# Score products without block masks contract over 64 rows, the two heads of a pair in the two row halves of TensorE

### What is the reference?

```python
def one_chunk(args):                     # q_c: 8 queries, kb, vb: keys and values by blocks of 256
    own = (ci * QC) // BLK
    gate = einsum('bhqd,bhnd->bhqn', q_c, k_mean)
    gate = where(blk_ids < own, gate, -inf)
    gval, gidx = lax.top_k(gate, topk)   # topk = 3
    s_sel = einsum('bhqd,bhqkld->bhqkl', q_c, kb[gidx]) + bias[t5_bucket(rel_sel)]
    s_sel = where(isfinite(gval), s_sel, -inf)
    s_own = einsum('bhqd,bhld->bhql', q_c, kb[own]) + bias[t5_bucket(rel_own)]
    s_own = where(rel_own >= 0, s_own, -inf)
    p = softmax(concatenate([s_sel, s_own]))
    return einsum(p_sel, vb[gidx]) + einsum(p_own, vb[own])
```

### What was edited?

A score product runs over rows 0 to 63 (even head) or 64 to 127 (odd head) alone in all steps with T < 2, and for T >= 2 in the steps of the last 256 keys of the block, which need no mask (kt >= 4T + 2). With that the mask rows need no clearing, and the semaphore for it goes. The loop over a step's two heads, with the changed line:

```diff
-                        elif g >= nblk:
-                            e.wait_ge(qz_s, 2 * (g // nblk))
...
                     for par in range(2):
                         k = begin(e, ("sc", st, par))
-                        keys = (kst[par] if T >= 2 else Kt[:, pr, :])[:, kt * 128:(kt + 1) * 128]
-                        e.matmul(ps[k][:, lo:TB], lhsT=keys, rhs=Qa[par][:, pr, lo:TB], start=True, stop=True).then_inc(full[k], 1)
+                        keys = kst[par] if T >= 2 else Kt[:, pr, :]
+                        rw = slice(0, 128) if T >= 2 and kt < 4 * T + 2 else slice(64 * par, 64 * par + 64)
+                        e.matmul(ps[k][:, lo:TB], lhsT=keys[rw, kt * 128:(kt + 1) * 128], rhs=Qa[par][rw, pr, lo:TB], start=True, stop=True).then_inc(full[k], 1)
...
                     e.memset(kn2r[:], 0.0).then_inc(seq0, 1)
-                    if b:
-                        e.wait_ge(pv_s, plan.steps_before[b * nblk] * 2)
-                        e.memset(Qa[0][64:128, :, :], 0.0).then_inc(qz_s, 1)
-                        e.memset(Qa[1][0:64, :, :], 0.0).then_inc(qz_s, 1)
```

More of the change, by code:

```diff
@@ L747, in build_nc @@
         mt_s = sem("mask_rows_even")
-        qz_s = sem("mask_rows_cleared")
         hot_in = sem("block_rows_in")
```

### What did one profiled run look like?

One profiled execution on the slowest core, in us unless ns is written; L12 is line 12 of the kernel. 1 busy time (PEld: TensorE's weight loads), 2 busy tenths in 40 slices (PEclk: granted clock), 3 DMA queues, 4 the chain that ended last, 5 costly groups with the idle time before them and its releaser, 6 DMA issues.

```text
span 3662.1 us, 70548 instructions; the slowest of 8 cores (3644.0 to 3662.1 us)
## 1 busy us (share of the span) xinstructions
PE 3410.0 (93%) x21814; PEld 1691.5 (46%) x21814; DVE 1693.7 (46%) x3882; ACT 2032.4 (55%) x4014; POOL 155.7 (4%) x290
## 2 busy tenths in 40 slices
PE   4767889999999999999999999999999999998988
PEld 2333444444445444444445445444445545444433
DVE  1333634636363543636454453735555463734322
ACT  1456565666456565666456565666546466664211
POOL 1000000010000010010000000010000000010000
PEclk9877899999999999999999999999999999999999
DMA  9999756445555555545554654545464544634544
GB/s 235 226 165 172 138 142 184 143 122 168 157 177 157 173 144 165 145 142 162 162 185 132 191 142 148 165 136 166 142 204 135 189 142 136 185 107 137 166 141 135
DMA packets 484818, 582.31 MB, mean 159 GB/s; under 512 B 16527, under 2 KB 449103, under 8 KB 484468
## 3 DMA queue, kind: packets, MB, share of 16 engines
q1 hardware_dynamic: 434132, 517.05, 46.4%
q0 software_dynamic: 37856, 48.16, 8.7%
q10 hardware_dynamic: 12480, 12.58, 1.3%
HBM read 553.54 MB, written 61.87 MB: 168 GB/s over the span
## 4 chain that ended last, share of the span: by engine, by line
PE 82%; DMA 7%; ACT 4%; issue 3%; DVE 3%; ACTq 0%; DVEq 0%; POOL 0%; SPq 0%; POOLq 0%
PE ps L1079 24%; PE ps L1033 21%; PE ps L1019 8%; PE ps L1042 8%; PE ps L1189 6%; PE ps L1065 5%; PE ps L1201 4%; DMA s_wslot<-wb 2%; DMA s_arena<-w_ada 2%; PE ps L1007 2%; DMA s_wslot<-wb_in 2%; ACT s_on L1388 1%; DMA s_hT<-s_Kt 1%; ACT s_Pt L1409 1%; DVE s_ro L1579 1%
## 5 line engine op out<-in xcount | busy, mean ns | idle before, releaser
L1409 ACT ACTIVATE s_Pt<-ps,s_nbias 128x512 bf16<-128x512 f32 (+3 forms) x1280 | 729.4, 621 | 555.3 <-PE ps L1189 477.1
L1033 PE MATMUL ps<-s_hT,s_wslot 128*128 128x512 bf16 x4096 | 981.6, 382 | 55.4 <-DMA s_wslot<-wb 38.5
L1079 PE MATMUL ps<-s_wslot,s_arena 128*128 128x512 bf16 x4096 | 935.2, 379 | 0.0
L1033 PEld LDWEIGHTS ps<-s_hT,s_wslot 128*128 128x128 bf16 x4096 | 371.6, 98 | 451.5 <-issue 86.5
L1079 PEld LDWEIGHTS ps<-s_wslot,s_arena 128*128 128x128 bf16 x4096 | 380.0, 98 | 409.5
L1688 DVE TENSOR_TENSOR s_arena<-s_arena 128x512 bf16<-128x512 bf16 x512 | 217.5, 425 | 608.5 <-ACT s_arena L1419 600.6
L1419 ACT ACTIVATE s_arena<-ps 128x512 bf16<-128x512 f32 x448 | 266.5, 596 | 342.2 <-PE ps L1033 341.0
L1042 PE MATMUL ps<-s_wslot,s_hT 128*128 128x512 bf16 x1536 | 353.2, 382 | 16.1 <-DMA s_wslot<-wb_in 13.8
L1019 PE MATMUL ps<-s_hT,s_wslot 128*128 128x512 bf16 x1536 | 349.8, 387 | 3.6 <-DMA s_wslot<-wb_in 3.6
L1189 PE MATMUL ps<-s_Qa,s_hT 128*128 128x512 bf16 (+3 forms) x896 | 251.8, 357 | 33.7 <-ACT s_Pt L1409 26.2
L1201 PEld LDWEIGHTS ps<-s_Vn,s_Pt 128*128 128x128 bf16 x4352 | 220.2, 99 | 135.4 <-issue 35.6
(11 more groups left out here) (186 smaller groups left out, 3193.6 us busy)
## 6 DMA issues: line engine op xcount, KB each, us to landing
s_wslot<-wb SPq DMA_DIRECT2D x256, 1024.0 KB, 6.4
s_wslot<-wb_in SPq DMA_DIRECT2D x93, 1024.0 KB, 6.8
s_R<-x SPq DMA_DIRECT2D x124, 512.0 KB, 8.0
s_wslot<-wb_out SPq DMA_DIRECT2D x32, 1024.0 KB, 7.3
out<-s_x SPq DMA_DIRECT2D x60, 512.0 KB, 4.5
wb<-w_ff POOLq DMA_DIRECT2D x16, 1024.0 KB, 29.1
s_hT<-s_Kt POOLq DMA_DIRECT2D x224, 64.0 KB, 3.5
s_arena<-w_ada SPq DMA_DIRECT2D x4, 2048.0 KB, 29.3
```

The lines of the kernel that those rows point to most:

```text
L1033: mm = e.matmul(ps[k][:, :], lhsT=wv(sl)[:, kc, c0:c0 + 128], rhs=hT[1][:, kc, :], start=(kc == 0), stop=(kc == 7), skip_group_check=True)
L1079: mm = e.matmul(ps[k][:, :], lhsT=uT[:, fc, tt * 128:(tt + 1) * 128], rhs=wv(sl)[:, fl, :], start=(fc == 0), stop=(fc == 31), skip_group_c ...
L1409: e.activation(out=Pt[:, (2 * st + par) % NPT, lo:TB], in_=ps[k][:, lo:TB], func=AF.Exp, bias=nbias[:, h:h + 1], scale=1.0).then_inc(free[ ...
```

### How fast was the old version?

| | |
|---|---|
| time, median of 3 runs | 3660.92 us (3659.74 to 3665.17) |
| the profiled execution's own time | 3663.6 us |
| its span, slowest core | 3662.1 us (cores 3644.0 to 3662.1) |
| TensorE busy | 3410.0 us, 93% |
| ScalarE busy | 2032.4 us, 55% |
| VectorE busy | 1693.7 us, 46% |
| exponentials L1409, 1280 of them | 729.4 us, mean 621 ns |
| granted TensorE clock, slowest core | 0.969 |

### What did the forecast say?

TensorE was taken to bound the kernel (82% of the chain that ended last). Per-pair losses at four widths summed to 22 us, of which about 13 reach the end: 3674 us, slower by 0.36%, range 3644 to 3695 us.

### Did it help?

The kernel needs nearly the same time, 0.49% more.

The kernel became slower: 1.0049 times the time before, 95% interval 1.0033 to 1.0064, over runs of both kernels on the same chip. 3664.12 us (median of nine) became 3682.5 us in the profiled execution, whose eight cores took 3662.9 to 3681.0 us. The plain median of the nine runs of the changed kernel, 3692.23 us, includes runs in which the cores of one die were held at a lower clock (up to 4229.77 us), and the ratios and medians in this document leave those out.

The account below looks back on a forecast made before the run.

Parts of the forecast that it names:

- the step on the first two blocks: Blocks without MLP products: ScalarE sets the pace there, so the 48 of 256 pairs in them add nothing to the end.
- a cut of about 6 us: Pairs outside the first two blocks: some meet an idle TensorE, so only about 13 us in all reach the end.
- The change of arrangement: Around each half-height pair of score products: 0.10 us to enter and 0.08 us to leave, read from the gate products.
- The stagger within a pair: Second product of each pair: its own weight load and semaphore add an estimated 0.05 us.
- The gain and loss by width: Per pair of 512, 384, 256, 128 columns: 0.23 us added against stream saved, net +0.01, +0.07, +0.12, +0.18 us.
- The share that reaches the end: Whole kernel: of the 22 us summed over all 256 pairs, about 13 us reach the end.
- The clears of the mask rows: VectorE: the two dropped clears of 1.8 us, three times, were off the path.

### Why was the prediction right?

It forecast a loss of 0.36%, 3674 us, from an added switching cost larger than the stream time saved. The measured ratio is 1.0049 (1.0033 to 1.0064). The direction and the mechanism were right, the step on the first two blocks missed, and part of the nearness in size is luck: one term that was too large made up for one that was too small, and a cut of about 6 us had no row behind it.

**The main cause: entering and leaving the half-height arrangement of the array costs 0.20 us per pair of score products, and what running the pair side by side gives back is one product's stream, 0.22 us at 512 columns but only 0.06 us at 128.** Beside MLP work the gap ahead of a pair grew from 216 to 312 ns and the one behind by 103 ns at every width (the 128-column pair of T = 3 blocks apart). With only the odd head at half height, where nothing runs side by side, every pair beside MLP work took 0.20 us longer than before and the kernel took 3709.2 us against 3668.4 us on that chip.

- *The change of arrangement, forecast 0.18 us from the gate products in the trace of before:* measured 0.096 + 0.103 us. Eight short products over 64 rows that stood in the kernel all along had this price beside them, 0.10 us in front and 0.08 behind. The Trainium skill, "TensorEngine Tiling (Array Packing)", section Tiling Modes, says that a change of the tiling mode drains TensorE. The trace fits that: at each change the weight load, which otherwise starts 214 ns ahead of its product beneath the one before, is held back until 4 ns ahead of it. The drain itself the trace doesn't show, as it has starts and modelled ends only.
- *The stagger within a pair, forecast 0.05 us:* measured 3 ns. No row stood behind this term, and it was too large. The Trainium skill, "TensorE: Matmul & The Clock Gate", section "Part 3: Packing small matmuls — row/col tiling", gives a start offset of about 4 ns for each further product in different row groups, and the trace agrees with 3 ns. The sum of both terms came out near (0.23 us forecast; 0.20 and 0.01 in the first value product measured) because one was 0.02 us too small and the other 0.05 us too large, which is luck.
- *The gain and loss by width, forecast +0.01, +0.07, +0.12, +0.18 us:* measured -0.014, +0.040, +0.093, +0.146 us, plus 0.010 us behind each. So the loss is in the narrow pairs, and there the change has nothing to save. With only the 256- and 128-column pairs at half height the eleven blocks from 3 to 13 took 8.2 us more, with only the 512- and 384-column pairs 1.6 us more, with all of them 9.7 us more.
- *The share that reaches the end, forecast 13 us:* the forecast prices of the 208 pairs beside MLP work add up to 19 us, and the cut to 13, for pairs that meet an idle TensorE, came without a row. At the measured prices these pairs cost 13.8 us. From the start of block 3 to that of block 14 the kernel lost 9.7 us, and blocks 2, 14 and 15 by the same prices add 1.0, 1.0 and 0.4 us, which makes 12.1 us. TensorE is the bottleneck there and nearly all of the added time is paid; at T = 3 a part of it falls into a wait that was there before (the 128-column pair there took 432 ns from the product ahead to the one behind, and takes 474, where the other blocks went from 328 to 474). So 13 and 12.1 us lie this close because the prices were 0.01 to 0.02 us a pair too high and the cut was too deep.
- *The first two blocks, said to cost nothing because ScalarE sets the pace:* this was the step that missed. In the second of them TensorE was the busier engine before the change: 114.6 of the 151 us from 235 to 386 us, where ScalarE was busy for 89.5 (core 1). That block grew from 151.5 to 156.5 us, and in that stretch the granted clock fell from 0.76 to 0.78 on six cores to 0.70 to 0.74. With full-height products in these two blocks alone the block took 151.2 us at 0.75 to 0.82. Over both blocks the loss was 4.6 us (299.7 to 304.3). That the lower clock is the way by which it arose fits, but isn't shown, as clock and switching cost weren't separated: with only the wide pairs at half height the clock was 0.69 to 0.71 and the block took 156.0 us, and with only the narrow ones it was 0.75 to 0.79, as before, and the block still took 154.1 us (148.0 to 156.7 from core to core).
- *The clears of the mask rows, said to be off the path:* the changed kernel dropped them, and the block behind them grew by about what the pairs cost (1.4 us; wide and narrow pairs with the clears kept 0.2 + 1.0). Nothing came back.

The 12.1 us and the 4.6 us make 16.7 of the 18.5 us by which the last product's start moved (3641.8 to 3660.3 us, median of the cores). The rest isn't traced to a cause, and medians of cores needn't add up. It doesn't sit in one place: block 0 began 2.0 us earlier, block 2 grew by 3.3 us where its pairs cost 1.0, and from the start of block 15 to the last product's start it took 521.6 instead of 517.3 us where the pairs cost 0.4. These stretches scatter by as much: block 2 took 1.9 us more also with the wide pairs alone at half height, of which it has none, and the last stretch took 515.7 to 524.5 us over the six kernels.

### What carries over to other kernels?

In this kernel, products over half the rows, two side by side, pay only where the stream time saved is more than one entry and one exit of the arrangement: 0.20 us, about one 512-column product. Group several such pairs under one entry, or leave short ones at full height, all the more where they alternate with full-height work on a TensorE that is busy all the time. None of the runs grouped pairs; what speaks for it is that the eight short products over 64 rows that stood in the kernel all along start 12 to 26 ns apart and pay one entry and one exit. And read the price from the gaps between starts around a group that already runs so, not from the group's own busy time: that of the 512-column score products fell by 18.6 us while the kernel lost 18.

### What did the runs show of the hardware?

- Two products over different row halves and into different banks start 3 ns apart although each has its own weight load and its own semaphore increment.
- The price of the arrangement is the same for products of 128 to 512 columns and for one half-height product as for two: 96 ns in, 103 ns out, and 10 ns more for the first short product behind. All of this is at the full clock.
- At each change the weight load is held back too: it starts 4 ns ahead of its product, where without a change it starts up to 214 ns ahead, beneath the product before.
- From 85 to 500 us, where TensorE has gaps, the change kept it at the lower clock for about 34 us longer (median of the cores 165 us before, 199 us after; 171 us with full-height products in the first two blocks). That was not expected, and why it does so is open.
